# Depthwise convolution by shifted copies on TensorE, tokens loaded first, modulation on ScalarE, in a two-layer diffusion backbone

**Profile.** How to read it: one execution, slowest core, us unless ns; L and a number is a source line. 1 busy time by engine, 2 the same in 40 slices (tenths; PEclk the granted TensorE clock), 3 DMA queues, 4 the chain that set the end, 5 groups by cost and what they waited for, 6 DMA issues and landing times.

```text
span 1840.0 us, 21606 instructions
## 1 busy us (share of the span) xinstructions
PE 1654.1 (90%) x7803; PEld 1327.2 (72%) x7803; DVE 1354.2 (74%) x1409; ACT 991.2 (54%) x875; POOL 251.8 (14%) x317
## 2 busy tenths in 40 slices
PE   3777978799999999787759999999999999999993
PEld 2455546588788886655758888888888888888882
DVE  1688964755546666678349888888888889898985
ACT  0413743222122123358237777878787878787873
POOL 1292231210010010565220000000000000000000
PEclk8889988899999999789869999999999999999997
DMA  9344452463445555120069999999999999999995
GB/s 317 118 138 137 137 160 69 130 213 126 149 138 177 189 172 161 57 73 20 0 263 371 375 386 365 396 370 400 362 398 360 406 355 402 357 408 349 406 364 192
DMA packets 194836, 458.47 MB, mean 249 GB/s; under 512 B 9184, under 2 KB 101344, under 8 KB 194784
## 3 DMA queue, kind: packets, MB, share of 16 engines
q1 hardware_dynamic: 191456, 449.37, 66.9%
q0 software_dynamic: 1664, 5.24, 0.8%
q10 hardware_dynamic: 1664, 3.16, 0.6%
HBM read 441.49 MB, written 16.25 MB: 249 GB/s over the span
## 4 chain that ended last, share of the span: by engine, by line
issue 49%; PE 33%; DVE 8%; POOL 4%; ACT 3%; DMA 2%; ACTq 0%; POOLq 0%; DVEq 0%
PE bank L1401 26%; PE bank L1427 2%; DVE conv_out L1038 2%; DMA pos_t<-in_pos_t 2%; PE bank L1391 2%; DVE h L1023 1%; POOL tap_diags L565 1%; POOL pool_product L554 1%; POOL conv_out L556 1%; PE bank L1414 1%; DVE w_lo L929 1%; DVE rstd L989 1%; PE bank L1494 1%; DVE rec_conv L1054 1%; PE bank L1503 1%
## 5 line engine op out<-in xcount | busy, mean ns | idle before, releaser
L607 ACT ACTIVATE w_hi<-raw 128x2048 fp32r<-128x2048 f32 (+1 forms) x375 | 680.7, 1829 | 290.3 <-PE bank L1636 92.5
L1267 DVE TENSOR_TENSOR w_lo<-raw,w_hi 128x2048 fp32r<-128x2048 f32 (+1 forms) x317 | 678.9, 2168 | 98.8 <-ACT w_hi L607 98.7
L1401 PE MATMUL bank<-h_hi,w_hi 128*128 128x512 f32 (+1 forms) x736 | 293.1, 398 | 79.0 <-POOL h_lo L533 42.5
L1401 PE MATMUL bank<-h_hi,w_lo 128*128 128x512 f32 (+1 forms) x736 | 280.4, 381 | 0.0
L1401 PE MATMUL bank<-h_lo,w_hi 128*128 128x512 f32 (+1 forms) x736 | 279.7, 380 | 0.0
L1636 PE MATMUL bank<-w_hi,xe_hi 128*128 128x512 f32 x864 | 255.1, 377 | 1.5 <-DVE xe_lo L1299 1.5
L1636 PE MATMUL bank<-w_hi,xe_lo 128*128 128x512 f32 x864 | 252.6, 374 | 0.0
L1636 PE MATMUL bank<-w_lo,xe_hi 128*128 128x512 f32 x864 | 251.9, 373 | 0.0
L1401 PEld LDWEIGHTS bank<-h_hi,w_hi 128*128 128x128 f32 x736 | 146.8, 199 | 116.1 <-issue 40.1
L929 DVE TENSOR_TENSOR w_lo<-raw,w_hi 128x2048 fp32r<-128x2048 f32 (+1 forms) x58 | 132.0, 2283 | 64.8 <-ACT w_hi L607 64.8
L1636 PEld LDWEIGHTS bank<-w_hi,xe_lo 128*128 128x128 f32 x864 | 152.5, 188 | 29.1
(11 more groups left out here) (205 smaller groups left out, 1813.9 us busy)
## 6 DMA issues: line engine op xcount, KB each, us to landing
raw<-in_moe_w SPq DMA_DIRECT2D x250, 1024.0 KB, 7.4
raw<-in_moe_w SPq DMA_DIRECT2D x72, 768.0 KB, 5.4
raw<-in_w_mod SPq DMA_DIRECT2D x40, 1024.0 KB, 6.0
raw<-in_ffn_w SPq DMA_DIRECT2D x30, 1024.0 KB, 5.4
raw<-in_w_in SPq DMA_DIRECT2D x16, 1024.0 KB, 5.6
first_mod<-in_w_mod SPq DMA_DIRECT2D x8, 1024.0 KB, 23.7
raw<-in_w_out SPq DMA_DIRECT2D x8, 1024.0 KB, 5.1
x_by_slot<-zeros SPq DMA_DIRECT2D x12, 512.0 KB, 7.2
```

The source lines that it names most:

```text
L607: return nc.scalar.activation(dst, src, ACT.Copy, scale=scale)
L1267: inc(V.tensor_tensor(wl[s][:, 0:n], raw[i % NR][:, 0:n], wh[s][:, 0:n].bitcast(F32), ALU.subtract), "e_lo")
L1401: last = mm(dst, l_[:, w_], r_[:, k, sel], start=(n == 0), stop=(n == 3 * k_n - 1))
```

**Starting point.**

| what | before |
|---|---|
| median of 3 runs | 1842.82 us (1842.77 to 1844.13) |
| profiled execution, and its span | 1841.91 us, 1840.0 us |
| PE, DVE, ACT, POOL busy in the span | 1654.1, 1354.2, 991.2, 251.8 us |
| granted TensorE clock, mean | 0.949 of full |
| last piece of layer 0's first input product ends | 79.3 us |
| last input product of layer 0 ends | 232.4 us |
| layer 0's feed-forward norm, root | 331.4 us |
| layer 1's mixer norm, root | 734.5 us |
| layer 1's expert norm, root | 926.3 us |

**Computes.**

```python
h_x = modulate(rmsnorm(x, norm1_g[l]), sh1x, sc1x)     # h_c alike, from the context
u = h @ w_in                                           # 1024 -> 2048
r, gate, v = u[..., :512], u[..., 512:1024], u[..., 1024:]
# recurrent half: 4-tap conv, gates by block-diagonal maps, two scans, times gelu(gate)
# convolution half:
g = v[..., :512] * sigmoid(v[..., 512:])
g = dwconv(g, dw_w, dw_b, (15, 15))                    # 31 taps, one filter per channel
conf = silu(layernorm(g, ln_g, ln_b))
out = concatenate([lru, conf]) @ w_out
x = x + g1x * out
```

**Change tried.** All four chunks of the convolution go to TensorE. VectorE writes the gated values of a chunk to a buffer; GpSimd stores it to memory and loads it back four times, shifted by 0, 1, 2 and 3 columns, so that the 128 rows hold 32 channels at four shifts. A product with a 128x32 matrix then does four taps of 32 channels, and 8 products for each of the 4 groups of channels do a chunk. There is one buffer of copies, and one PSUM bank. The tap matrices are made by one VectorE instruction a chunk. The tokens and the position table are loaded ahead of the modulation weights on the same queue (only 64 columns of half of the table are loaded); the parameter rows go over GpSimd's queue. The norm's scale and shift move from VectorE to ScalarE, and the low halves of activations from GpSimd to VectorE (those of the feed-forward stay). The weight ring stays three deep.

```diff
-POOL_CHUNK, DVE_CHUNKS, PE_CHUNKS = 0, ((0, 1, 2), (0, 1)), ((3,), (2, 3))
+QUADS, GROUPS, GC = 8, 4, 32
+CONV_AFTER = ({2: 0, 3: 1, 5: 2, 6: 3}, {3: 0, 4: 1, 6: 2, 7: 3})
...
 SyncE
-            inc(sp.dma_start(K[:, :], consts), "consts_in", 16)
+            inc(sp.dma_start(K[:, 0:K_IOTA], consts[:, 0:K_IOTA]), "consts_in", 16)
...
+            for t in range(2):
+                inc(sp.dma_start(xrow[:, t, :], ctx[0, t * P:(t + 1) * P, :]), "x_in", 16)
+                inc(sp.dma_start(xrow[:, 2 + t, :], tokens_in[0, t * P:(t + 1) * P, :]), "x_in", 16)
+            inc(sp.dma_start(pos[:, 0:KD // 2, :], pos_rows[:, 0:KD // 2, :]), "pos_in", 16)
+            inc(sp.dma_start(pos[:, KD // 2:KD, 0:GRID], pos_rows[:, KD // 2:KD, 0:GRID]), "pos_in", 16)
...
 GpSimd (conv, diagonals and the low halves of activations go)
+            def shift_copies(l, pair):
+                some = slice(0, 2) if l == 0 else slice(1, 2)
+                n0 = 0 if l == 0 else GW
+                for h in range(2):
+                    c_ = 2 * pair + h
+                    pool.wait_ge(sem["glu_done"], KL * l + c_ + 1)
+                    pool.wait_ge(sem["pad_zero"], 4 * (l + 1))
+                    inc(pool.dma_start(gs[l, c_, :, n0:2 * GW].rearrange("p (s n) -> p s n", n=GW), glu[:, h, some, :]), "glu_out", 16)
+                pool.wait_ge(sem["glu_out"], 32 * (2 * l + pair + 1))
+                for h in range(2):
+                    c_ = 2 * pair + h
+                    if KL * l + c_:
+                        pool.wait_ge(sem["pe_conv"], KL * l + c_)
+                    for j in range(GROUPS):
+                        src = gs[l, c_, :, :].rearrange("(g c) n -> c g n", c=GC)[:, :, n0 + j:2 * GW]
+                        inc(pool.dma_start(g4[GC * j:GC * j + GC, :, n0:2 * GW - j], src), "taps_in", 16)
...
 ScalarE
+            def modulate(l, which):
+                sh = 0 if which == 1 else 3 * KD
+                act.wait_ge(sem["amp_done"], AMP[(l, which)])
+                for k in range(KD):
+                    m_ = cnt["h32"]
+                    act.wait_ge(sem["scaled"], cnt["scaled"] + 1)
+                    if m_ >= 2:
+                        act.wait_ge(sem["hL_done"], m_ - 1)
+                    for v_, half in ((1, slice(0, C)), (0, slice(C, T))):
+                        ins = nc.scalar.activation(h32[:, m_ % 2, half], norm_t[:, (0, 1, 3)[k % 3], half], ACT.Identity,
+                                                   scale=amp[:, k, v_:v_ + 1], bias=mt[l][:, sh + k, v_:v_ + 1])
+                        inc(ins, "h32_done" if v_ == 0 else "ctx_done")
+                    cnt["scaled"] += 1
+                    round_h(hH[:, k, :], slice(0, T))
...
 VectorE (conv goes; norm keeps the scaling by the inverse root)
+            def low(dst, n_sel):
+                m_ = state["low"]
+                dve.wait_ge(sem["hH_done"], m_ + 1)
+                hi_ = hH[:, dst, n_sel].bitcast(F32)
+                inc(V.tensor_tensor(hL[:, dst, n_sel], h32[:, m_ % 2, n_sel], hi_, ALU.subtract), "hL_done")
+                state["low"] += 1
+            def tap_diags(l, c_):
+                if KL * l + c_ >= 2:
+                    dve.wait_ge(sem["pe_conv"], KL * l + c_ - 1)
+                shape = [P, QUADS, GROUPS, GC]
+                inc(V.tensor_tensor(td[:, c_ % 2, :, :, :], mask32[:, :].unsqueeze(1).unsqueeze(1).to_broadcast(shape),
+                                    taps_of(l, c_).unsqueeze(3).to_broadcast(shape), ALU.mult), "td_done")
...
 TensorE
+            def conv(l, c_):
+                m_ = KL * l + c_
+                pe.wait_ge(sem["td_done"], m_ + 1)
+                pe.wait_ge(sem["taps_in"], 64 * (m_ + 1))
+                if m_:
+                    pe.wait_ge(sem["pe_conv_out"], m_)
+                for q in range(QUADS):
+                    for g in range(GROUPS):
+                        dst = bank[B_CONV][GC * g:GC * g + GC, 0:T if l == 0 else C]
+                        if l == 0:
+                            dst = dst.rearrange("p (s n) -> p s n", s=2)
+                            src = g4[:, g, :].rearrange("p (s n) -> p s n", s=2)[:, :, 4 * q:4 * q + C]
+                        else:
+                            src = g4[:, g, GW + 4 * q:GW + 4 * q + C]
+                        last = mm(dst, td[:, c_ % 2, q, g, :], src, start=(q == 0), stop=(q == QUADS - 1))
+                inc(last, "pe_conv")
```

More of the change, by code:

```diff
@@ L40 @@
 FAR = 1000.0
-GW = 2 * PAD + C
+GW = 288
 RW = RPL + RPR + C
+GRID = 64
 K_ID, K_UP, K_ONE, K_IOTA, K_IOTA8, K_COMB, K_W = 0, 128, 256, 384, 512, 520, 522
@@ L193, in dit_kernel @@
     pos, _, e_ = sb("pos_t", [P, KD, S], at=e_)
-    first_at = [hH_at + i * UW * 4 for i in range(4)] + [e_ + i * UW * 4 for i in range(3)] + [wl2_at]
+    first_at = [hH_at + i * UW * 4 for i in range(4)] + [e_ + i * UW * 4 for i in range(3)] + [scratch - UW * 4]
     first = [sb(f"first_mod{i}", [P, UW], at=at)[0] for i, at in enumerate(first_at)]
@@ L301, in win_col @@
         return WIN_BASE[WIN[i][0]] + WIN[i][1] * UC
[L303 to L325, removed]
     def lru_at(u, behind):
@@ L334, in lru_at, with convs, conv_outs @@
         return found
+    def convs(u):
+        return [(l, c_) for l in range(DEPTH) for i, c_ in CONV_AFTER[l].items() if AT[("win", l, i)] == u]
+    def conv_outs(u):
+        return [(l, c_) for l in range(DEPTH) for i, c_ in CONV_AFTER[l].items()
+                if min(AT[("win", l, i)] + (2, 1)[l], AT[("wout", l, 0)]) == u]
     def by_dve(unit):
@@ L381, in dit_kernel @@
     LN_STEPS = 2 * KL + 1
+    AMP = {(0, 1): 2, (0, 2): 4, (1, 1): 6, (1, 2): 7}
     DECAY_ALL = 3 * DEPTH
@@ L523, in load_block_diag @@
                             inc(pool.dma_start(dst, src), "bd_in", 16)
+            for tile, at, src in PARAM_ROWS:
+                inc(pool.dma_start(prow[at:at + src.shape[0], tile, :], src), "params_in", 16)
             pool.wait_ge(sem["bd_zero"], 1)
             load_block_diag(0)
[L528 to L566, removed]
@@ L569, in _ @@
             for l in range(DEPTH):
-                full = side(l, "x")
-                conv(l)
-                diagonals(l)
+                for pair in range(2):
+                    shift_copies(l, pair)
                 if l == 0:
@@ L575, in _ @@
                     load_block_diag(1)
[L576 to L579, removed]
                     for j in range(2 * sum(FFN_GROUPS)):
@@ L627, in hi @@
                 inc(copy(wh[s][:, 0:n], raw_of(u)[:, 0:n]), "hi_done")
-            cnt = dict(table=0, sq=0, h32=0)
+            cnt = dict(table=0, sq=0, h32=0, scaled=0)
             def squares(srcs):
@@ L660, in x_squares, with norm_root @@
                     squares([(xT[:, :, k, :] if full == 0 else xT[:, 1, k, :], n)])
-            def norm(l, which, full):
+            def norm_root(l, which, full):
                 n = T if full == 0 else C
                 sqrt_table()
-                x_squares(l, which, full, range(KD if (l, which) == (0, 1) else SUMMED, KD))
+                x_squares(l, which, full, range(0 if (l, which) == (0, 1) else SUMMED, KD))
                 act.wait_ge(sem["sum_mm"], cnt["sq"])
@@ L750, in _ @@
                     hi(u + 2)
-                if kind == "ad" and a == 0 and KD // 2 <= i < KD:
-                    x_squares(0, 1, 0, range(2 * i - KD, 2 * i - KD + 2))
+                if u == 0:
+                    norm_root(0, 1, 0)
                 if u == AT[("ad", 0, KD)]:
@@ L761, in _ @@
                 if kind == "win" and i == 0:
-                    norm(a, 1, 0)
+                    if a:
+                        norm_root(a, 1, 0)
+                    modulate(a, 1)
                 for l, c_ in lru_at(u, 1):
@@ L771, in _ @@
                 if kind == "f1" and i == 0:
-                    norm(0, 2, 0)
+                    norm_root(0, 2, 0)
+                    modulate(0, 2)
                 if kind == "win" and win_kind(i) == "values" and i in LRU_AT:
@@ L807, in _ @@
                         inc(copy(gH[:, j % KD, :], gt[:, j % 2, :]), "gH_done")
-            norm(1, 2, 1)
+            norm_root(1, 2, 1)
             for t in range(2):
@@ L885, in _ @@
             V = nc.vector
-            state = dict(step=0, h32=0, mod=0, norm=0, scaled=0)
+            state = dict(step=0, h32=0, mod=0, low=0)
             def step(ins):
@@ L895, in _ @@
             inc(V.tensor_copy(par[:, 4, 0:R_MEND], bank[B_MISC][:, 0:R_MEND]), "misc_ready")
-            dve.wait_ge(sem["misc_ready"], 1)
+            dve.wait_ge(sem["consts_in"], 32)
+            ident = K[:, K_ID:K_ID + P]
+            step(V.tensor_tensor(mask32[:, :], ident[:, 0:GC], ident[:, GC:2 * GC], ALU.add))
+            step(V.tensor_tensor(mask32[:, :], mask32[:, :], ident[:, 2 * GC:3 * GC], ALU.add))
+            step(V.tensor_tensor(mask32[:, :], mask32[:, :], ident[:, 3 * GC:P], ALU.add))
             def mod_sums(u):
@@ L974, in mods, with inverse_root @@
```

(134 more changed lines are left out.)

146 lines of the change are left out of this document (53 added, 93 removed).

**Estimate beforehand.** It took a late position table to hold the opening, VectorE layer 0's mixer and a GpSimd chain layer 1; 22 + 8 + 5 + 20 + 8 + 2 = 65 us gained gave 1778 us, range 1760 to 1800.

**Outcome.** New time over old: 0.9754, so faster.

The changed kernel takes 1797.31 us (median of 4 runs, 1796.39 to 1800.38) against 1842.99 us before. The ratio is 0.9754, with a 95% interval of 0.9737 to 0.9771: 45.7 us faster, where 65 were forecast. The time lies in the range of the forecast, near its upper end.

The account below looks back on a forecast made before the run.

Parts of the forecast that it names:

- The opening: Up to layer 0's first input product: ends near 57 us, not 79, the eighth weight block deciding; 22 us gained.
- A norm step: Each norm: two ScalarE activations of 0.4 us and 0.64 us rounding give about 1.7, not 2.2; 4 us per norm.
- Four column groups at once: Convolution on TensorE: four 32-column groups run at once, so a chunk costs 8 products, 7 us.
- The strongest way to the other side: Column groups run one after another: 3 x 28 us more in layer 0, 3 x 14 in layer 1, about 1900.
- Layer 0's input products: From 79 to 232 us: convolution 28 us instead of 21, stalls 14 us instead of 29; 8 us gained.
- The tail behind the last product: Behind the last product, with the low halves off GpSimd: 5 us gained.
- the layer norms: At the layer norms: 2 us gained.
- the GpSimd chain: Layer 1, 763.9 to 806 us: the chain on GpSimd goes, input products fill part of it; 20 us gained.
- The round trip of the copies: Copies of the convolution's input through memory: a smaller loss, some 10 us a pair, if TensorE waits for it.
- later norms: The two norms after the opening's: 8 us gained together.

**Why the prediction was right in direction and range, and its gain 19 us too large.**

The main cause of the faster time is that the convolution's taps, the norm's scale and shift and the low halves of activations no longer stand on VectorE and GpSimd ahead of what TensorE needs. In layer 0's input products VectorE's busy time fell from 134.0 to 64.7 us, and TensorE's wait for VectorE's low halves of the weights from 28.0 to 7.1 us; in the old kernel with one tap of the 31 on every engine and nothing else changed, that wait was 11.3 us. In layer 1 TensorE waits no less than before, but has less to do: four taps go into one product, and the taps took 15.7 us of TensorE's time instead of 32.4.

Of the 43.4 us gained ahead of the expert loop, 12 belong to the convolution: reduced to one tap in the old kernel it gave back 47 us, left out of the new one 35. Another 3 to 6 belong to the opening's order (put into the old kernel alone it saved 6.2 us by the medians, 3.2 at the expert root), and 6 to 8 to modulation on ScalarE (put back on VectorE it cost 6.5 us by the medians, 8.1 at the expert root). These shares leave 17 to 22 us that no run isolated. They belong to what else was changed (the low halves of activations leaving GpSimd, half of the position table not loaded) or to the changes together: the old kernel with one tap and the new one with no convolution still differ by 16.9 us up to layer 0's layer norm and by 9.4 in layer 1. Of the 9.4, 5.8 lie between the mixer root and the end of the first products behind the norm. Part of that is TensorE's clock: through that norm it stayed at half with the old steps of 2.2 us and was back at full 12 us after the root with the new ones. How much of the whole comes from the low halves is open, as no run moves them alone.

Point by point:

- **The opening, forecast 22 us, measured 12.3.** The forecast held that the position table's late landing decided, and then the eighth weight block near 36 us. This step failed twice. The loads moved alone in the old kernel gave nothing (1841.4 against 1842.6 us), because the last squares stood behind weight work in ScalarE's program. And in the changed kernel the ninth block, the first of the input projection, decides: it lands at 41.5 us, with its rounding (1.9), its low half (2.3), the reciprocal (3.3) and the scalings (1.3) in a row behind it. Putting the reciprocal and two scalings earlier in VectorE's program started the first product 4.9 us sooner, and the time fell by another 5 to 6 us.
- **A norm step, forecast 1.7 us against 2.2, and 4 us a norm.** The size is right: the steps are 1.65 us and the feed-forward stage gained 4.1. The sum behind it is not: two activations of 0.4 and a rounding of 0.64 make 1.44. The two ScalarE passes take 0.59 us each, 1.1 together, and the rounding adds 0.55 to the step. That the forecast figure was met is luck in part.
- **Four column groups at once, 7 us a chunk.** Right: 7.0 us in layer 0, and 3.6 in layer 1 for three chunks (the last took 4.7, at a lower granted clock). The strongest way to the other side, groups one after another, did not come. The Trainium skill, "TensorEngine Tiling (Array Packing)", section "Key Properties", says that different tiles can load weights and multiply in parallel, and this trace agrees: 32 matmuls of 512 columns took 7.07 us, while two full-width products of 512 columns took 1.91, which would be 30.6 us for 32 of them.
- **Layer 0's input products, forecast 8 us, measured 8.3.** The mechanism is right, the closeness is luck: two misses cancel. TensorE's work grew by 11.0 us and not 7, as the old taps in this stretch had taken 17.0 us of it and not 21. Its idle time fell from 28.4 to 9.1 us and not to 14.
- **The tail behind the last product, forecast 5 us, and the layer norms, 2.** Measured 3.8 from the last product to the feed-forward root. The mechanism held: from the last low half of a weight to the first output product it took 8.4 us with the activations' low halves on GpSimd and 5.5 with them on VectorE (0.7 of the difference is a bias of the old convolution). In layer 1 the output projection's stretch gained 1.0. The size forecast was about 2 us too high.
- **Layer 1, forecast 20 us from the GpSimd chain and 4 from the norm; 14.8 measured.** This step failed in its reading of the chain. The chain of waits lay on GpSimd for 42 us, and I took part of that for time to be won. TensorE was multiplying meanwhile: it was busy 52.5 of 62.4 us in that stretch, and waited for the diagonals only 4.5 us in the stage. After the change the stretch is 62.5 us. Besides the norm (3.5) the gain came behind it, where the last taps and diagonals had held up the layer norm: 74.0 us became 63.5. TensorE's busy time fell by 16.1 us there and its idle time rose by 5.6.
- **What holds layer 1 now.** TensorE waits 12.0 us for the recurrent half's short convolution, which stands in VectorE's program behind the low half of a weight block further on. With the short convolution put first, 7.9 us of that wait went but only 3.6 reached the end of the stage; ScalarE is busy 35.3 of 37.2 us in the stretch of the last recurrent chunks.
- **The round trip of the copies.** Forecast as some 10 us a pair if TensorE waits. It waits twice, 2.0 us in layer 0 and 1.9 in layer 1. Store and loads take 18 us in layer 0 (from 85.7 to 103.8 us), and there are input products to do meanwhile.

Forecast and measured, term by term: opening 22 and 12.3, products 8 and 8.3, tail and layer norms 7 and about 5, later norms and GpSimd chain 28 and about 18. What is missing is in the opening and in layer 1's chain, about 10 us each. The time lies in the range because the range went 22 us above the forecast and the miss was 19.

**What to carry to other kernels.**

A chain of waits that lies on an engine for 42 us is no price of 42 us: set beside it what the engine that does the main work was busy with and what it waited for. Its waits can be won back, and so can its own work when that gets cheaper; here layer 0's products gained by the first and layer 1 by the second. When a late load is moved forward, follow every instruction that uses it in each engine's program, as each can stand behind other work; here the load alone gave nothing and the whole order 6.2 us. A wait that the profile puts down to no engine can still be one for a transfer: look when the loads land. To price a part of a kernel, leave it out in the old and in the new form and compare stages, and read only stages that its values can't lengthen.

**What the runs showed of the hardware.**

A scale and shift of 128x256 on VectorE takes 0.41 us alone and 1.36 us when it is issued while GpSimd does a low half of 128x512, which takes 1.30. The timeline of the kernel before, in layer 1's norm:

```profile
741.15 0.41 DVE L1021 TENSOR_SCALAR h<-norm_tmp,norm_scale,mod_t 128x256 f32<-128x256 f32 x1
741.37 1.30 POOL L533 TENSOR_TENSOR h_lo<-h,h_hi 128x512 fp32r<-128x512 f32 x1 [48.04 <-ACT h_hi L607]
741.47 1.35 DVE L1023 TENSOR_SCALAR h<-norm_tmp,norm_scale,mod_t 128x256 f32<-128x256 f32 x1
```

The first of the two, begun just before GpSimd's, is not slowed; the second ends 0.15 us behind it. The prediction took the 2.2 us step as VectorE's own work. The Trainium skill, "SBUF — State Buffer", section "Who interferes with whom", says that a VectorE instruction in a mode that uses two ports shares a pair of them with GpSimd, that whichever issues first holds the pair for its whole length while the other is blocked, and that `tensor_scalar`, the form used here, can enter such a mode. In order and length this trace agrees (the second waits out GpSimd's 1.30 us); which ports were used it does not show. Taking GpSimd away is not enough, though: with scale, shift and low halves all on VectorE and GpSimd idle the step is 2.04 us, with the scale and shift on ScalarE 1.65.

The granted TensorE clock came back sooner in layer 1's norm after the change. The rows are the kernel before, then the changed one twice, then the changed one with the scale and shift back on VectorE (columns as in the tables of stretches: stretch, length, busy time of TensorE, its weight loads, VectorE, ScalarE and GpSimd, granted clock, DMA share, GB/s):

```profile
739.00:759.00 20.00, 12.94 (x50) 11.20 (x51) 15.86 (x28) 6.80 (x11) 10.40 (x8) 0.50 0.00 0
...
710.00:718.00 8.00, 4.33 (x18) 3.63 (x18) 6.25 (x11) 6.97 (x14) 0.00 (x0) 0.57 0.00 0
718.00:738.00 20.00, 16.89 (x107) 14.92 (x108) 11.99 (x17) 12.40 (x18) 1.68 (x3) 1.00 0.24 75
...
717.80:733.80 16.00, 9.83 (x37) 8.51 (x38) 15.22 (x33) 5.39 (x9) 0.00 (x0) 0.50 0.00 0
```

In all three kernels TensorE waits 7.5 to 8.7 us for the norm's first low half, and the clock falls to the lower of its two levels, 1.2 of 2.4 GHz. With norm steps of 2.2 and of 2.04 us, after each of which TensorE waits again, it stays there through the norm; with steps of 1.65 us it is back at full 12 us after the root. The last row's kernel differs from the changed one only in where scale and shift are done and in the low half's place one step later, so in this norm the clock goes with the length of the step.
